# A hybrid decoder layer: half of the feed-forward weights' large transfers move to GpSimd's queue, and the first normalisation's gamma and beta to VectorE and TensorE

## The edit

The double blocks with an odd number are issued by GpSimd in its own queue, with two semaphores of their own (`second_in`); SyncE skips them. GpSimd's three passes for `x1` are gone. VectorE multiplies `nrm` by gamma in four pieces (step `x1`), and beta is added in PSUM in step `skip`, by matmuls of `lnrow` with a selecting matrix that ScalarE has scaled by ALPHA. Beta needs no spreading of its own any more, so there are 8 pieces of `lnrow` in place of 12. `x1_move` stands one block of down weights earlier.

```diff
--- before.py
+++ after.py
@@ -82,7 +82,7 @@
     return units + [("dn", j, part, n) for part, n in ((0, 6), (6, 2)) for j in (PAIRS - 2, PAIRS - 1)]
 
 
-LN_PIECES = 12
+LN_PIECES = 8
 HALVES = [(what, i, start + n) for what, i, start, count in weight_units() for n in range(count)]
 FIRST_HALF = {(what, i): h for h, (what, i, part) in reversed(list(enumerate(HALVES)))}
 PART_HALF = {half: h for h, half in enumerate(HALVES)}
@@ -263,7 +263,9 @@
         start = FIRST_HALF["dn", n // 2] + 4 * (n % 2)
         at(start, ("lnrow", n))
         at(start + 3, ("lnrow_e", n))
-    at(FIRST_HALF["dn", 6], ("x1_move", 0))
+    for q in range(4):
+        at(FIRST_HALF["dn", 2 + q // 2] + 2 + 4 * (q % 2), ("x1", q))
+    at(FIRST_HALF["dn", 5], ("x1_move", 0))
     for n in range(2):
         start, i = FIRST_HALF["dn", LN_PIECES // 2 + n], 4 + 2 * n
         at(start, ("diag", i), ("diag", i + 1))
@@ -477,8 +479,8 @@
     g1row = over("g1row", [Q, D], F32, 128)
     res = over("res", [Q, D], F32, 32)
     nrm = over("nrm", [Q, D], F32, 40)
-    lnrow = over("lnrow", [4, D], F32, 88)
-    ln1r = over("ln1r", [OWN, 2, D], F32, 72)
+    lnrow = over("lnrow", [4, D], F32, 16)
+    ln1r = over("ln1r", [OWN, D], F32, 72)
     u2f = over("u2f", [P, KT, Q], F32, 96)
     u2H, u2L = over("u2H", [P, KT, Q], F32R, 100.25), over("u2L", [P, KT, Q], F32R, 104.5)
 
@@ -515,12 +517,13 @@
         o_ready osq_ready orms_ready orstd_ready o_step ot_done oh_ready ol_ready
         diag_ready grow_done grow_ready
         y_step stat_step sd_ready rstd_ready n_ready n_done uf2_ready uf2_vector u2h_ready u2l_ready
-        ln_vec ln_done ln_ready fold_step x1_step resid_in
+        ln_vec ln_done ln_ready sel_ready fold_step x1_step resid_in
         h_ready ht_done base_ready tap_step sil_ready prod_ready vh_ready vl_ready
         end_hi end_lo y_ready fold_done both_done both_ready scaled_ready fin_ready""".split()
     S = {n: nc.alloc_semaphore(n) for n in names}
     x_in = [nc.alloc_semaphore(f"x{s}_in") for s in range(X_RING)]
     late_in = [nc.alloc_semaphore(f"late{n}_in") for n in range(LATE - 1)]
+    second_in = [nc.alloc_semaphore(f"second{n}_in") for n in range(2)]
     end_in = [nc.alloc_semaphore(f"end{n}_in") for n in range(4)]
     landed = [nc.alloc_semaphore(f"ring{s}_in") for s in range(RING + MORE + 2)]
     wH += [over(f"wHmore{s}", [P, HALF], F32R, kb) for s, kb in enumerate((56, 64, 128, 24))]
@@ -549,6 +552,13 @@
 
         return duo[(n - FFN_BLOCK) % (RING + MORE) // 2]
 
+    def second_queue(n):
+        return paired(n) and (n - PAIR_FROM) // 2 % 2 == 1
+
+    def second_use(n):
+        of = SLOTS[pair_head(n)]
+        return sum(second_queue(m) and SLOTS[m] == of for m in range(PAIR_FROM, n, 2))
+
     def freed(item):
 
         what, i = item
@@ -561,7 +571,9 @@
 
     def block_ready(item):
         n = BLOCK_AT[item]
-        return landed[SLOTS[pair_head(n)]], 16 * SLOT_COUNT[n]
+        if second_queue(n):
+            return second_in[(n - PAIR_FROM) // 4 % 2], 16 * ((n - PAIR_FROM) // 8 + 1)
+        return landed[SLOTS[pair_head(n)]], 16 * (SLOT_COUNT[n] - second_use(n))
 
     def half_ready(h):
 
@@ -608,6 +620,19 @@
 
     with nc.Block() as block:
 
+        @block.gpsimd
+        def _(pool):
+
+            for n in range(PAIR_FROM, PAIR_TO, 2):
+                if not second_queue(n):
+                    continue
+                if BEFORE[n + 1] is not None:
+                    pool.wait_ge(*freed(RING_BLOCKS[BEFORE[n + 1]]))
+                elif SLOTS[n] >= RING:
+                    pool.wait_ge(S["y_step"], 8)
+                pool.dma_start(duo_at(n)[:], block_source(RING_BLOCKS[n])[0])\
+                    .then_inc(second_in[(n - PAIR_FROM) // 4 % 2], 16)
+
         @block.sync
         def _(sp):
 
@@ -621,7 +646,7 @@
                     sp.dma_start(xk[:, k % X_RING, :], x_t[k]).then_inc(x_in[k % X_RING], 16)
                     continue
                 n = BLOCK_AT[item]
-                if pair_head(n) != n:
+                if pair_head(n) != n or second_queue(n):
                     continue
                 last = n + 1 if paired(n) else n
                 if BEFORE[last] is not None:
@@ -655,19 +680,6 @@
                 sp.wait_ge(S["fin_ready"], n + 1)
                 sp.dma_start(out[:, cols], outf[:, cols]).then_inc(S["out_done"], 16)
             sp.wait_ge(S["out_done"], 16 * len(OUT_PARTS))
-
-        @block.gpsimd
-        def _(pool):
-
-            pool.wait_ge(S["n_done"], 4)
-            pool.wait_ge(S["ln_ready"], 8)
-            nc.gpsimd.tensor_tensor(out=nrm[0:OWN, :], in0=nrm[0:OWN, :], in1=ln1r[:, 0, :], op=ALU.mult)\
-                .then_inc(S["x1_step"], 1)
-            pool.wait_ge(S["x1_step"], 1)
-            for c, to in enumerate((x1[0:OWN, :], nrm[0:OWN, D // 2:D])):
-                cols = slice(c * D // 2, (c + 1) * D // 2)
-                nc.gpsimd.tensor_tensor(out=to, in0=nrm[0:OWN, cols], in1=ln1r[:, 1, cols], op=ALU.add)\
-                    .then_inc(S["x1_step"], 1)
 
         @block.scalar
         def _(act):
@@ -880,11 +892,13 @@
                            bias=vecs[:, V_ONE:V_ONE + 1]).then_inc(S["grow_ready"], 1)
                 elif step == "lnrow_e":
                     act.wait_ge(S["ln_done"], i + 1)
-                    if i < 8:
-                        A_(ln1r[:, i // 4, i % 4 * T:(i % 4 + 1) * T], bank(H_BANK[i % 2], OWN), ACT.Copy)\
-                            .then_inc(S["ln_ready"], 1)
+                    if i == 0:
+                        act.wait_ge(S["row_in"], 32)
+                        A_(sel[:, 1, :], sel[:, 1, :], ACT.Copy, scale=ALPHA).then_inc(S["sel_ready"], 1)
+                    if i < 4:
+                        A_(ln1r[:, i * T:(i + 1) * T], bank(H_BANK[i % 2], OWN), ACT.Copy).then_inc(S["ln_ready"], 1)
                     else:
-                        A_(ln2r[:, (i - 8) // 2, i % 2 * T:(i % 2 + 1) * T], bank(H_BANK[i % 2]), ACT.Copy)\
+                        A_(ln2r[:, (i - 4) // 2, i % 2 * T:(i % 2 + 1) * T], bank(H_BANK[i % 2]), ACT.Copy)\
                             .then_inc(S["ln_ready"], 1)
                 elif step == "rows_in":
 
@@ -902,7 +916,7 @@
                     A_(fold[:, 3, :], ident[:], ACT.Copy, scale=ALPHA).then_inc(S["fold_step"], 1)
                 elif step == "x1_move":
 
-                    act.wait_ge(S["x1_step"], 3)
+                    act.wait_ge(S["x1_step"], 4)
                     act.dma_start(x1[OWN:P, :], nrm[0:OWN, D // 2:D]).then_inc(S["resid_in"], 16)
                 elif step == "warm":
 
@@ -1227,6 +1241,13 @@
                         for at in range(lo, hi, T // 2):
                             V.bn_stats(bst[:, 1, 2 * i + at * 2 // T, :], folded(i, at, at + T // 2))\
                                 .then_inc(S["stat_step"], 1)
+                elif step == "x1":
+
+                    cols = slice(i * T, (i + 1) * T)
+                    dve.wait_ge(S["n_done"], 4)
+                    dve.wait_ge(S["ln_ready"], i + 1)
+                    of = x1[0:OWN, cols] if i < 2 else nrm[0:OWN, cols]
+                    V.tensor_tensor(of, nrm[0:OWN, cols], ln1r[:, cols], ALU.mult).then_inc(S["x1_step"], 1)
                 elif step == "norm":
 
                     dve.wait_ge(S["stat_step"], 4)
@@ -1569,11 +1590,11 @@
                     if i == 0:
                         pe.wait_ge(S["row_in"], 32)
                     pe.wait_ge(S["h_ready"], i + 3)
-                    if i < 8:
-                        last = mm(bank(H_BANK[i % 2], OWN), sel[:, i // 4, OWN:2 * OWN],
-                                  lnrow[:, i % 4 * T:(i % 4 + 1) * T], True, True)
+                    if i < 4:
+                        last = mm(bank(H_BANK[i % 2], OWN), sel[:, 0, OWN:2 * OWN], lnrow[:, i * T:(i + 1) * T],
+                                  True, True)
                     else:
-                        r, c = 2 + (i - 8) // 2, i % 2
+                        r, c = 2 + (i - 4) // 2, i % 2
                         for side in range(2):
                             last = mm(bank(H_BANK[i % 2]), sel[:, r, (A_SIDE, B_SIDE)[side]],
                                       lnrow[:, (c + 2 * side) * T:(c + 2 * side + 1) * T], side == 0, side == 1)
@@ -1583,12 +1604,16 @@
                     if i == 0:
                         pe.wait_ge(S["fold_step"], 13)
                         pe.wait_ge(S["resid_in"], 16)
-                        pe.wait_ge(S["x1_step"], 3)
+                        pe.wait_ge(S["x1_step"], 4)
+                        pe.wait_ge(S["sel_ready"], 1)
                         pe.wait_ge(S["tap_step"], 16 * PAIRS)
                     if i == 1:
                         pe.wait_ge(S["grow_ready"], 8)
                     for lo, hi in FOLD_PARTS[i]:
                         mm(folded(i, lo, hi), fold[:, 3, :], x1[:, i * T + lo:i * T + hi], True, False)
+                        for side, place_of in enumerate((A_SIDE, B_SIDE)):
```

(3 more changed lines are left out.)

## The program it belongs to

```python
def reference(x, c, positions, w_ada, b_ada, w_in, ..., ln1_g, ln1_b, w_up, conv_w, conv_b, w_down, ln2_g, ln2_b):
    for layer in range(DEPTH):                                   # DEPTH = 1
        mod = jax.nn.silu(c) @ w_ada[layer] + b_ada[layer]
        sh1, sc1, g1, sh2, sc2, g2 = [m[:, None, :] for m in jnp.split(mod, 6, axis=-1)]
        u = x * (1.0 + sc1) + sh1
        y = token_mixer(u, positions, ...)                       # gated linear attention + dilated attention
        x = layer_norm(DEEPNORM_ALPHA * x + (1.0 + g1) * y, ln1_g[layer], ln1_b[layer])
        u = x * (1.0 + sc2) + sh2
        y = conv_ffn(u, w_up[layer], conv_w[layer], conv_b[layer], w_down[layer])
        x = layer_norm(DEEPNORM_ALPHA * x + (1.0 + g2) * y, ln2_g[layer], ln2_b[layer])
    return x

def conv_ffn(u, w_up, conv_w, conv_b, w_down):
    h = u @ w_up                                                 # 2048 -> 2 x 5632
    ...                                                          # causal depthwise conv of width 3
    a, g = jnp.split(y, 2, axis=-1)
    return (jax.nn.silu(g) * a) @ w_down
```

## Baseline

| what | before |
|---|---|
| time, median of 3 | 959.84 us |
| the profiled execution: its own time; span of its slowest core | 954.9 us; 953.1 us |
| busy: TensorE, VectorE, ScalarE, GpSimd | 849.4, 846.6, 578.9, 11.4 us |
| moved by DMA, mean rate | 317.11 MB, 333 GB/s |
| queue of SyncE (q1): MB, share of the 16 engines' span | 311.31, 96.2% |
| queue of ScalarE (q10): MB, share | 5.11, 1.6% |
| `duo<-w_pairs`: issues, size, issue to landing | 54, 2048 KB, median 18.3 us |
| `xn<-x_nat` on ScalarE's queue: issues, size | 4 from 275.1 to 315.1 us, 1024 KB |
| chain of waits: VectorE, DMA, TensorE, ScalarE | 36%, 32%, 20%, 7% |

### Profiler output for the unedited kernel

How to read it: one execution, slowest core, us unless ns; L and a number is a source line. 1 busy time by engine, 2 the same in 40 slices (tenths; PEclk the granted TensorE clock), 3 DMA queues, 4 the chain that set the end, 5 groups by cost and what they waited for, 6 DMA issues and landing times.

```text
span 953.1 us, 10751 instructions; the slowest of 8 cores (948.4 to 953.1 us)
## 1 busy us (share of the span) xinstructions
PE 849.4 (89%) x3844; PEld 564.7 (59%) x3844; DVE 846.6 (89%) x1098; ACT 578.9 (61%) x837; POOL 11.4 (1%) x7
## 2 busy tenths in 40 slices
PE   4857879997888898989999799999999999899996
PEld 1645556784555467978875455556555555555554
DVE  5799898899899899988889999978979988888998
ACT  2311212634644554647777678797876877878884
POOL 0000000000000000000000000000004000000000
PEclk9978989898998999999999888888889999899998
DMA  8999999999999999999999999999999999999994
GB/s 275 342 338 332 333 337 339 340 332 336 340 342 342 335 340 338 342 338 327 332 340 344 341 334 336 346 344 343 341 342 340 333 332 344 356 331 337 344 338 163
DMA packets 39438, 317.11 MB, mean 333 GB/s; under 512 B 4469, under 2 KB 5047, under 8 KB 9812
## 3 DMA queue, kind: packets, MB, share of 16 engines
q1 hardware_dynamic: 38162, 311.31, 96.2%
q10 hardware_dynamic: 1223, 5.11, 1.6%
HBM read 315.62 MB, written 0.52 MB: 332 GB/s over the span
## 4 chain that ended last, share of the span: by engine, by line
DVE 36%; DMA 32%; PE 20%; ACT 7%; issue 5%; SPq 0%; ACTq 0%; DVEq 0%
PE ps L1316 20%; DMA duo<-w_pairs 14%; DMA ring<-w_stream 13%; DVE wL L994 11%; DVE ring L1007 11%; DMA ring<-w_ada_t 5%; DVE wLmore L994 4%; ACT wH L703 3%; DVE tmp L1049 1%; DVE uL L1054 1%; ACT wHmore L703 1%; DVE wsum L1151 0%; DVE zL L1185 0%; DVE yc L1293 0%; DVE yc L1299 0%
## 5 line engine op out<-in xcount | busy, mean ns | idle before, releaser
L1007 DVE CUSTOM_DVE_ANT_0 ring<-ring,csil 128x2048 f32<-128x2048 f32 x91 | 206.8, 2286 | 15.0 <-ACT csil L687 9.3
L703 ACT ACTIVATE wH<-ring 128x1024 fp32r<-128x1024 f32 (+1 forms) x138 | 138.5, 1041 | 101.1 <-DMA ring<-w_stream 91.3
L994 DVE TENSOR_TENSOR wL<-ring,wH 128x1024 fp32r<-128x1024 f32 (+1 forms) x136 | 158.0, 1206 | 34.6 <-ACT wH L703 34.0
L994 DVE TENSOR_TENSOR wLmore<-duo,wHmore 128x1024 fp32r<-128x1024 f32 x108 | 131.5, 1269 | 20.1 <-ACT wHmore L703 19.9
L994 DVE TENSOR_TENSOR wL<-duo,wH 128x1024 fp32r<-128x1024 f32 x108 | 125.2, 1219 | 21.4 <-ACT wH L703 20.8
L1316 PE MATMUL ps<-uH,wH 128*128 128x512 f32 x208 | 90.2, 434 | 41.9 <-DVE uL L1054 27.6
L703 ACT ACTIVATE wHmore<-duo 128x1024 fp32r<-128x1024 f32 x108 | 107.1, 1052 | 29.5 <-DMA duo<-w_pairs 27.8
L703 ACT ACTIVATE wH<-duo 128x1024 fp32r<-128x1024 f32 x108 | 105.9, 1048 | 27.3 <-DMA duo<-w_pairs 26.2
L1316 PE MATMUL ps<-uH,wL 128*128 128x512 f32 x208 | 88.4, 425 | 0.0
L1316 PE MATMUL ps<-uL,wH 128*128 128x512 f32 x208 | 88.1, 424 | 0.0
L706 ACT ACTIVATE uH<-tmp,mod 128x512 fp32r<-128x512 f32 x16 | 11.6, 723 | 109.5 <-DVE tmp L1049 109.5
(11 more groups left out here) (243 smaller groups left out, 1544.4 us busy)
## 6 DMA issues: line engine op xcount, KB each, us to landing
duo<-w_pairs SPq DMA_DIRECT2D x54, 2048.0 KB, 18.3
ring<-w_ada_t SPq DMA_DIRECT2D x91, 1024.0 KB, 13.1
ring<-w_stream SPq DMA_DIRECT2D x63, 1024.0 KB, 11.7
more<-w_stream SPq DMA_DIRECT2D x9, 1024.0 KB, 18.1
ring<-w_first SPq DMA_DIRECT2D x8, 912.0 KB, 11.6
xk<-x_t SPq DMA_DIRECT2D x16, 256.0 KB, 12.5
xn<-x_nat ACTq DMA_DIRECT2D x4, 1024.0 KB, 11.9
value_slot<-w_ada_t SPq DMA_DIRECT2D x4, 1024.0 KB, 12.9
```

The costliest lines, as they stand in the source:

```text
L703: A_(split_half(i)[0][:, 0:size], raw, ACT.Copy).then_inc(S["w_hi"], 1)
L994: V.tensor_tensor(lo[:, 0:size], raw, hi[:, 0:size].bitcast(F32), ALU.subtract)\
L1007: V.tensor_tensor_reduce(out=slot[:], in0=slot[:], in1=csil[:], scale=1.0, scalar=0.0, op0=ALU.mult, op1=ALU.add, accum_out=mod[:, i:i + 1])\
```

## Timing with the edit

The edit cost 0.87% of the run time.

The changed kernel is slower. On the chip of the first comparison it took 968.92 us (median of 9 runs) beside 958.87 us for the kernel before (9 runs); the ratio is 1.0087, 95% interval 1.0058 to 1.0116, which is 8.4 us on 959.84. These two profiles differ by more than the change: the profiled execution of the kernel before took 954.9 us, less than any of the nine beside which the change was timed (lowest 957.75), and the granted clock of core 1 over the whole span was 0.954 before and 0.899 after.

The account below looks back on a forecast made before the run. Weight transfer was taken to bound the kernel where the change acts. 959.8 us plus 3.1 us for added matmuls gave 962.9, a little off for the chance that the queues help: 962.3 us, 955.5 to 968.5 in 8 of 10 cases.

Parts of the forecast that it names:

- double blocks that land late: Feed-forward weights: if GpSimd's queue issues late or delivers more slowly, TensorE waits and the time is worse than forecast; slower 0.48.
- The second queue: Feed-forward weight transfers: half of 54 transfers of 2 MB change queue; about nothing expected, as two in flight share the rate.
- The rival, 346 GB/s in place of 340: Double blocks: two queues keep memory busier, 327 us in place of 333, kernel ends at about 957 us; faster 0.33.
- What is taken off GpSimd and ScalarE, and what VectorE gets for it: GpSimd's three passes, four row spreads with evictions, and VectorE's four multiplications: off the path, so no effect.
- What is added: Tail after the last weights: added matmuls lie inside TensorE's 25.33 us chain, nothing behind has slack; 3.1 us more.
- Two more matmuls beside each of the residual's three: Residual's block in the tail: 1.53 us for 1,024 columns, two matmuls of the same columns beside each, 3.1 us.

## Review

### Why the prediction was right in direction and too small

The main cause of the loss is the six matmuls that add beta in PSUM (the beta matmuls), which the change puts into the last stretch of TensorE's work. With all transfers in SyncE's queue and these matmuls as in the change, the kernel took 965.31 us beside 957.45 us; with the double blocks in two queues and the matmuls left out, it took 958.07 us on the same chip.

The forecast was 962.3 us, 2.5 us slower (955.5 to 968.5). Measured was a ratio of 1.0087 (1.0058 to 1.0116), 8.4 us, which makes 968.2 us. The direction and the place were right, the size was not. That 968.2 still lies inside the range is luck: the room above was left for double blocks that land late, and they landed as soon as before.

- **The second queue was to bring about nothing.** That held. With half the double blocks in GpSimd's queue and the beta matmuls left out of the tail, the kernel took 958.07 us beside 957.45 us (1.0005, 0.9997 to 1.0014), and on another chip 1.0021 (0.9998 to 1.0044). In the mean of the eight cores' spans it was 0.7 us more on both chips, so a small cost is possible. The transfers of the changed kernel landed in 18.3 us (SyncE's) and 18.0 us (GpSimd's), as in 18.3 us before. The rival, 346 GB/s in place of 340, did not come: with two queues and no beta matmuls it was 341 GB/s from 560 to 880 us, before 340 (core 7 of each).
- **What is taken off GpSimd and ScalarE, and what VectorE gets for it, was to change nothing.** That held: with one queue and no beta matmuls, but all the rest of the change, the kernel took 953.04 us beside 953.2 us (1.0001, 0.9987 to 1.0015).
- **What is added was to lie on the path, with nothing behind it that has slack.** That held, and it is where the main cause acts: one queue and the beta matmuls as in the change gave 1.0078 (1.0065 to 1.0091), and on another chip 1.0079. That is nearly the whole loss of the change. TensorE works without a gap from 930.2 us to the last statistics (core 1 of the changed kernel), so each microsecond put in is one at the end.
- **Two more matmuls beside each of the residual's three were to cost 2 x 1.53 = 3.1 us.** This term was mis-sized. The block (the residual's three matmuls and what stands between them) grew not by 3.1 but by 4.7 us at full clock (6.23 against 1.53), by 5.3 us on core 1 of the changed kernel, and by 6.0 us in the mean of eight cores on one chip. Three things were missed. First, 1.53 us is the distance to the next start, less than the matmuls' own time; set apart from the next matmuls by a change of rows they take 1.81 us, and the same columns twice with 4 rows take 3.63 us. Second, each change between 128 rows and 4 costs some 0.2 us, and there the weights are not loaded ahead: grouping the nine matmuls, with two changes in place of six, brought the block from 6.23 to 5.44 us. Third, the clock.
- **The clock was not in the sum at all.** Inside the block or right behind it the granted clock goes from 1.00 to the lower level, 1.2 GHz, on every core of the changed kernel, and the matmuls that follow come every 0.43 us in place of 0.23. From the block's end to the first matmul that adds the projected rows it took 6.09 us in the mean in place of 3.90, 2.2 us more. In the kernel without the beta matmuls the clock stayed at 1.00 over the same stretch, on all eight cores.

So the loss is, on the chip where both were run: block 6.0 us and lower clock behind it 2.2 us, 8.2 us in the tail for a difference of 7.2 us in the time; the block started 0.9 us earlier in the profile of the kernel that has the beta matmuls and one queue.

How much of the cost the kernel's time shows depends on the chip. The changed kernel took 1.0087 on one and 1.0053 (1.0033 to 1.0072) on another; with one queue and the beta matmuls grouped it took 1.0056 on one chip and 1.0008 (0.9988 to 1.0029) on that other, where the granted clock was 0.88 to 0.92 in place of 0.95. There the slower die already set the time before the change, at 955.9 us in the mean of its cores against 951.0 us on the other die; the grouped kernel added 5.1 us on the faster die and 2.1 us on the slower one, 3.6 us in the mean, and the changed kernel 8.8 us in the mean. Open stays why the slower die lost less. There the changed kernel's TensorE also reached the block at 931.4 us in the mean, the grouped kernel's with one queue at 927.9, which may be a cost of the second queue on that chip; no run shows the queue alone there. What makes the clock fall was not isolated either. With all six beta matmuls in the order of the change it fell on every core in all four profiles, with them grouped on all eight cores of one chip and six of the other, with half of them on four cores of eight; without them it stayed up through the same stretch.

### What to carry to other kernels

Work that is moved out of a helper engine must go where there is slack, and the last stretch in which one engine works alone is the worst place for it: a few matmuls there cost their time in full, while GpSimd's 11 us in the middle of a transfer-bound stage had cost nothing. Price an added matmul by its form and columns, not by its rows, add the price of a change of shape, and keep matmuls of one shape together. Full clock in the stretch before a change is no promise for the stretch after it: here TensorE was busy 5.00 of 5 us in both, and only with the added matmuls did the clock fall, so take the lower clock as a case of its own in the range. And where a change costs one core less than another, look at the spans of all cores, as the time is that of the slowest alone.

### What the runs showed of the hardware

- One record of 512 columns in float32 (a matmul has two) takes 0.43 us at full clock with 4 rows as with 128.
- A change between 128 and 4 rows costs about 0.2 us, and the load of the next weights then starts together with its matmul and not ahead of it.
- A 2 MB transfer from GpSimd's queue lands in 18.0 us beside 18.3 us from SyncE's, with both queues in use; its issue takes 0.53 us on GpSimd (0.33 us on SyncE), and the DMA share stays at 1.00 with 341 GB/s between 560 and 880 us (core 7, two queues without beta matmuls).
- The same nine matmuls at the same place cost 0.56% on one chip and 0.08% on another in the time of the slowest core, and 5.1 and 3.6 us in the mean of the cores.
